# Gates by scans, units of head 1 woven into head 0's recurrence, a spread change of stage, and w2 loaded in two parts

**Profiler page.** The page is one execution under the profiler, slowest core; times in us unless marked ns, Lnnn a source line. Parts: engine busy times, 40 slices in busy tenths (PEclk is TensorE's granted clock), DMA queues, the critical chain, the costliest instruction groups (busy, mean ns, idle before and its releaser), DMA issues.

```text
span 1173.6 us, 19664 instructions; the slowest of 8 cores (1164.9 to 1173.6 us)
## 1 busy us (share of the span) xinstructions
PE 1057.5 (90%) x6830; PEld 589.6 (50%) x6830; DVE 460.9 (39%) x991; ACT 386.7 (33%) x832; POOL 89.1 (8%) x167
## 2 busy tenths in 40 slices
PE   1399899999999998989999689899879999999998
PEld 0144344444444444555666445555534458565655
DVE  0261112322112356824554456766653236322211
ACT  2242121001211135445345366766763123311100
POOL 3000000000000001010001021101101000000000
PEclk9999899999999999999999989999978999999999
DMA  9999668333744502233153271200077606988011
GB/s 171 234 157 168 110 92 148 61 52 70 132 72 83 99 18 37 41 78 90 37 109 82 74 110 45 64 11 28 10 131 122 116 1 109 163 153 165 6 55 54
DMA packets 31313, 104.43 MB, mean 89 GB/s; under 512 B 7988, under 2 KB 17332, under 8 KB 22900
## 3 DMA queue, kind: packets, MB, share of 16 engines
q0 software_dynamic: 16784, 81.60, 41.3%
q1 hardware_dynamic: 14436, 21.59, 5.6%
HBM read 173.22 MB, written 11.55 MB: 157 GB/s over the span
## 4 chain that ended last, share of the span: by engine, by line
PE 77%; DMA 8%; ACT 6%; DVE 4%; issue 4%; POOL 1%; another core or an unknown queue 0%; DVEq 0%; ACTq 0%; POOLq 0%
PE ps L929 13%; PE ps L1010 10%; PE ps L1049 9%; PE ps L1128 9%; PE ps L1430 7%; PE ps L1069 5%; DMA arena<-w_ada 4%; PE ps L1117 4%; DMA wring<-f1w 4%; PE ps L909 4%; PE ps L1112 4%; PE ps L1366 3%; ACT arena L1732 2%; PE ps L1340 2%; PE ps L1444 2%
## 5 line engine op out<-in xcount | busy, mean ns | idle before, releaser
L929 PE MATMUL ps<-hh,wring 128*128 128x512 bf16 x864 | 192.6, 383 | 0.0
L1861 DVE TENSOR_TENSOR arena<-arena,ps 128x512 bf16<-128x512 f32 (+1 forms) x110 | 69.5, 634 | 276.3 <-PE ps L929 173.9
L1522 ACT ACTIVATE arena<-ps 128x512 f32<-128x512 f32 (+1 forms) x110 | 60.9, 555 | 307.5 <-PE ps L929 197.6
L1128 PE MATMUL ps<-hh,wring 128*128 128x512 bf16 (+1 forms) x704 | 136.9, 343 | 5.3 <-ACT arena L1560 2.3
L929 PEld LDWEIGHTS ps<-hh,wring 128*128 128x128 bf16 x864 | 84.3, 99 | 106.6 <-issue 10.5
L1049 PE MATMUL ps<-hh,wring 128*128 128x512 bf16 (+1 forms) x704 | 114.9, 326 | 0.9 <-DVE arena L1861 0.9
L1010 PE MATMUL ps<-arena 128*128 128x512 bf16 x528 | 114.8, 379 | 0.0
L1128 PEld LDWEIGHTS ps<-hh,wring 128*128 128x128 bf16 x704 | 65.9, 98 | 62.2 <-issue 13.7
L1049 PEld LDWEIGHTS ps<-hh,wring 128*128 128x128 bf16 x704 | 68.8, 98 | 46.5 <-issue 1.4
L1010 PEld LDWEIGHTS ps<-arena 128*128 128x128 bf16 x528 | 51.6, 98 | 62.0 <-issue 0.4
L1117 PE MATMUL ps<-wring,hh 128*128 128x256 bf16 x576 | 69.9, 276 | 0.1
(11 more groups left out here) (244 smaller groups left out, 1270.6 us busy)
## 6 DMA issues: line engine op xcount, KB each, us to landing
arena<-w_ada POOLq DMA_DIRECT2D x18, 1024.0 KB, 18.4
wring<-w_ml POOLq DMA_DIRECT2D x14, 1024.0 KB, 8.8
wring<-f2w POOLq DMA_DIRECT2D x8, 1024.0 KB, 16.2
wring<-f1w POOLq DMA_DIRECT2D x6, 1024.0 KB, 15.5
arena<-w_mg POOLq DMA_DIRECT2D x6, 1024.0 KB, 25.6
arena<-f1w POOLq DMA_DIRECT2D x8, 704.0 KB, 49.1
arena<-f2w POOLq DMA_DIRECT2D x4, 1408.0 KB, 20.4
nC<-stage SPq DMA_DIRECT2D x16, 256.0 KB, 2.2
```

The costliest lines, as they stand in the source:

```text
L929: inst = E.matmul(ps[:, 0:n], wv[:, kc, j * 128:(j + 1) * 128], T.hh[:, g, kc, 0:n], start=(kc == 0), stop=(kc == KC - 1))
L1128: inst = E.matmul(ps[:, 0:w], wv[:, kc, c0:c0 + 128], hv(T, kc, t0, w), start=(kc == 0), stop=(kc == KC - 1))
L1861: V.tensor_tensor(dst, T.sil[idx % 2][:, 0:n], T.ps[2 * (idx % 3) + 1][:, 0:n], ALU.mult).then_inc(S.mul, 1)
```

**Timings so far.**

- time before, median of 3 runs: 1171.85 us (1171.83 to 1172.49)
- the profiled execution: time / span of its slowest core: 1175.4 us / 1173.6 us
- spans of the eight cores: 1164.9 to 1173.6 us
- busy over the span: PE, DVE, ACT, POOL: 1057.5 (90%), 460.9 (39%), 386.7 (33%), 89.1 us (8%)
- chain of waits, by engine: PE 77%, DMA 8%, ACT 6%, DVE 4%, issue 4%, POOL 1%
- 370 to 437 us: end of the first FFN: PE busy throughout
- 437 to 444 us: change of stage: PE busy 4.44 of 7.00 us, granted clock 0.76
- 444 to 505.8 us: units, gates' products, units, turn: PE busy 55.6 of 61.8 us
- 552 to 594 and 594 to 636 us: one head each, 17 units woven in: PE busy 39.2 of 42.0 us each

**Reference program.**

```python
h = x @ p['w_in'][l]                                    # q, k, v, o, gate and attention columns
hh = rmsnorm(x, g[0]) * (1 + m[1]) + m[0]               # m: silu(c) @ w_ada + b, nine vectors
x = x + 0.5 * m[2] * swiglu(hh, p['ffn1_w1'][l], p['ffn1_w3'][l], p['ffn1_w2'][l])
hh = rmsnorm(x, g[1]) * (1 + m[4]) + m[3]
y, ctx_out = token_mixer(hh, p, l, ctx)
x = x + m[5] * y
...
# in the mixer, for each head and direction, log_f = log_sigmoid(gate)
b = jnp.cumsum(fc, axis=-1)
log_d = jnp.where(tril, b[..., :, None] - b[..., None, :] + ic[..., None, :], -jnp.inf)
m_t = jnp.maximum(b + m[..., None], jnp.max(log_d, axis=-1))
dmat = jnp.exp(log_d - m_t[..., None])
s = jnp.einsum('bhtd,bhsd->bhts', qc, kc) * dmat
```

**Patch.**

- The prefix sums and prefix maxima of the gates, formerly shifted additions or maxima in 10, 8 and 2 x 8 steps, are one scan instruction each.
- The q and k units of head 1 move from ahead of the turn into the weave of head 0's recurrence.
- The `o` units run by block and group, the first four in banks of their own that come free before the last residual; the last norm's sums stand behind the first unit; ScalarE squares follow each pair of residuals; the scale and modulation of the group before are done in halves between residuals.
- The four quarters of w2 are loaded two and two, and three loads of w_ada stand ahead of the gate weights that they stood behind.

```diff
 def mixer_order():
     F = lambda us: [("F",) + u for u in us]
-    o = [("F", "o", c, g) for c in range(8) for g in range(2)]
-    out = o[:8] + [("GPX",), ("GPO",)] + o[8:] + F(of_head(0, "qkv")) + F(of_head(1, "qk")) + [("GTX",), ("GTO",)]
+    o = [("F", "o", c, g) for b in range(2) for g in range(2) for c in range(4 * b, 4 * b + 4)]
+    out = o[:8] + [("GPX",), ("GPO",)] + o[8:] + F(of_head(0, "qkv")) + F(of_head(1, "qk"))[:0] + [("GTX",), ("GTO",)]
     out += weave([("D", u, 0, d) for u in range(2) for d in range(2)], F(of_head(0, "x")))
     q0, k0, _ = attn_fills(0)
     first = [("F", "av", 0, i) for i in range(3)] + q0 + k0
-    rest = [F(of_head(1, "vx")), F(of_head(2, "qkvx")), F(of_head(3, "qkvx")), first]
+    rest = [F(of_head(1, "qkvx"))[0:], F(of_head(2, "qkvx")), F(of_head(3, "qkvx")), first]
     for h in range(4):
         out += weave(core_tokens(h), rest[h])
         out.append(("SQ", 2, h))
...
-def pool_w2_load(k, hf):
+def pool_w2_load(k, hf, quarters):
     G, T, S, I = k.nc.gpsimd, k.T, k.S, k.I
-    for q in range(4):
+    for q in quarters:
         if hf:
             G.wait_ge(S.o, 6 * (q + 1))
         G.dma_start(out=T.w2[:, q * 2816:(q + 1) * 2816], in_=I["f1w2"][hf, q]).then_inc(S.w2[q], 16)
-F1LOADS = ("g0", "a4", "g1", "a5", "w0", "g2", "a6", "a7", "a8", "g3", "a9", "a10", "a11", "g4", "w1", "a12", "a13",
-           "g5", "a14", "a15", "a16", "a17")
+F1LOADS = ("g0", "a4", "g1", "a5", "w0", "a6", "g2", "a7", "v0", "a8", "a9", "g3", "a10", "a11", "g4", "w1", "v1", "a12", "a13",
+           "a14", "g5", "a15", "a16", "a17")
...
+            pool_w2_load(k, n, (0, 1) if what[0] == "w" else (2, 3))
...
-            if hf == 1 and g > 0 and oc == 5:
+            if hf == 1 and g > 0 and oc == 2:
                 pe_norm(k, 3 + g - 1, 512)
-    pe_norm(k, 5, 512)
...
@@ -1096,14 +1095,15 @@
 def pe_fill(k, u):
     T, S, E = k.T, k.S, k.nc.tensor
     n = FILLS.index(u)
-    ps = T.ps[n % 2]
-    if n >= 2:
-        e, c = FILL_AT[FILLS[n - 2]]
+    ps = fill_bank(T, n)
+    if n >= 4:
+        e, c = FILL_AT[FILLS[n - 4 if n < 6 else n - 2]]
         E.wait_ge(S.pa if e == "A" else S.pv, c)
     else:
-        E.wait_ge(S.res, 48)
-        E.wait_ge(S.hh, 4 + n)
+        E.wait_ge(S.res, (43, 44, 46, 47)[n])
+    if n in (0, 4):
+        E.wait_ge(S.hh, 4 + n // 4)
     slot, val = RING[("ml", block_of(u))]
     wv = kcview(T.ring[slot], 512)
     E.wait_ge(S.wr[slot], val)
@@ -1129,9 +1129,15 @@
     inst.then_inc(S.pj, 1)
+def fill_bank(T, n):
+
+    return T.ps[(0, 1, 3, 4)[n] if n < 4 else n % 2]
+
+
 def pe_gates_others(k):
     T, S, E = k.T, k.S, k.nc.tensor
+    E.wait_ge(S.res, 48)
     E.wait_ge(S.hh, 6)
     E.wait_ge(S.g_wg, 16)
     pst = T.pst[0][:].bitcast(F32)
...
         if kind == "F":
+            if t[1:] == FILLS[1]:
+                pe_norm(k, 5, 512)
...
-def act_norm_squares(k, j, g, own, res=None):
+def act_norm_squares(k, j, g, own, res=None, parts=range(4), x1=None):
     T, S, A = k.T, k.S, k.nc.scalar
-    for i in range(4):
+    for i in parts:
+        if x1 is not None:
...
     act_norm_in(k, 1)
     act_ffn1(k)
     for g in range(3):
-        A.wait_ge(S.res, 24 + 8 * (g + 1))
-        act_norm_squares(k, 3 + g, g, False)
+        act_norm_squares(k, 3 + g, g, False, x1=24 + 8 * g)
         act_norm_root(k, 3 + g, 512)
     act_mixer(k)
...
-def dve_norm_scale(k, j, g, own):
+def dve_norm_scale(k, j, g, own, halves=(0, 1)):
     T, S, V = k.T, k.S, k.nc.vector
     V.wait_ge(S.nrt, j + 1)
+    a, b = 4 * halves[0], 4 * halves[-1] + 4
     for x, o, n in xpieces(T, g, own):
-        inst = V.tensor_tensor(T.hh[:, g, :, o:o + n], x[:], T.rstd[j % 2][:, o:o + n].unsqueeze(1).to_broadcast([128, KC, n]), ALU.mult)
-    inst.then_inc(S.nrx, 1)
-
...
             dve_residual(k, out, out % 6, oc, g, False, 0)
             out += 1
-            if hf == 1 and g > 0 and oc == 7:
-                dve_norm_scale(k, 3 + g - 1, g - 1, False)
-                dve_norm_mod(k, 3 + g - 1, g - 1, 512, 1)
+            if hf == 1 and g > 0 and oc in (3, 4):
+                dve_norm_scale(k, 3 + g - 1, g - 1, False, (oc - 3,))
+            if hf == 1 and g > 0 and oc in (5, 6):
+                dve_norm_mod(k, 3 + g - 1, g - 1, 512, 1, (oc - 5,))
     dve_norm_scale(k, 5, 2, False)
     dve_norm_mod(k, 5, 2, 512, 1)
...
-    src, sft, dst = 0, 1, 1
-    while sft < 768:
-        ch.wait()
-        ch.inc(V.tensor_tensor(X[dst], X[src], T.FX[src][:, 512 - sft:1280 - sft], ALU.add))
-        src, dst, sft = dst, 3 - dst, 2 * sft
-    P = T.FX[src]
+    ch.wait()
+    ch.inc(V.tensor_tensor_scan(X[1], T.onesf[0:64, 0:1].to_broadcast([64, 768]), X[0], 0.0, ALU.mult, ALU.add))
+    P = T.FX[1]
     ch.wait()
     ch.inc(V.tensor_copy(T.g1[:, 1:2], P[:, 1279:1280]))
     ch.wait()
...
     V.wait_ge(S.g_lo, 1)
-    src, sft, dst = 0, 1, 1
-    while sft < 256:
-        ch.inc(V.tensor_tensor(T.FO[dst][:, 128:384], T.FO[src][:, 128:384], T.FO[src][:, 128 - sft:384 - sft], ALU.add))
-        ch.wait()
-        src, dst, sft = dst, 3 - dst, 2 * sft
-    P = T.FO[src]
+    ch.inc(V.tensor_tensor_scan(T.FO[1][:, 128:384], T.onesf[0:64, 0:1].to_broadcast([64, 256]), T.FO[0][:, 128:384], 0.0, ALU.mult, ALU.add))
+    ch.wait()
+    P = T.FO[1]
     ch.inc(V.tensor_copy(T.g1[:, 8:9], P[:, 383:384]))
     ch.wait()
     ch.inc(V.scalar_tensor_tensor(out=P[32:64, 128:384], in0=T.FO[0][32:64, 128:384], scalar=T.g1[32:64, 8:9], in1=P[32:64, 128:384],
...
-    src, sft, dst = 0, 1, 1
-    while sft < 256:
-        ch.wait()
-        ch.inc(V.tensor_tensor(T.CO[dst][0:32, 128:384], T.CO[src][0:32, 128:384], T.CO[src][0:32, 128 - sft:384 - sft], ALU.max))
-        ch.inc(V.tensor_tensor(T.CO[dst][32:64, 128:384], T.CO[src][32:64, 128:384], T.CO[src][32:64, 128 + sft:384 + sft], ALU.max))
-        src, dst, sft = dst, 3 - dst, 2 * sft
     ch.wait()
-    U, R = T.CO[src][:, 128:384], T.CO[3 - src][:, 128:384]
+    fw, bw = T.CO[0][0:32, 128:384], T.CO[0][32:64, 383:127:-1]
+    ch.inc(V.tensor_tensor_scan(T.CO[1][0:32, 128:384], fw, fw, -3.0e38, ALU.max, ALU.max))
+    ch.inc(V.tensor_tensor_scan(T.CO[1][32:64, 383:127:-1], bw, bw, -3.0e38, ALU.max, ALU.max))
+    src = 1
+    ch.wait()
+    U, R = T.CO[src][:, 128:384], T.CO[2][:, 128:384]
     ch.inc(V.tensor_scalar(U, U, T.g1[:, 3:4], None, ALU.max))
     ch.wait()
...
```

More of the change, by code:

```diff
@@ L726, in pool_ffn1_loads @@
         else:
-            pool_w2_load(k, n)
+            pool_w2_load(k, n, (0, 1) if what[0] == "w" else (2, 3))
 def pool_w2f_load(k, q):
@@ L1469, in pe_program @@
     pe_ffn2(k)
-def act_norm_squares(k, j, g, own, res=None):
+def act_norm_squares(k, j, g, own, res=None, parts=range(4), x1=None):
     T, S, A = k.T, k.S, k.nc.scalar
-    for i in range(4):
+    for i in parts:
+        if x1 is not None:
+            A.wait_ge(S.res, x1 + 2 * (i + 1))
         sqv = T.sqb[i][:].rearrange("p (c n) -> p c n", c=2)
@@ L1786, in act_program, with dve_norm_mod @@
     act_ffn2(k)
-def dve_norm_scale(k, j, g, own):
+def dve_norm_scale(k, j, g, own, halves=(0, 1)):
     T, S, V = k.T, k.S, k.nc.vector
     V.wait_ge(S.nrt, j + 1)
+    a, b = 4 * halves[0], 4 * halves[-1] + 4
     for x, o, n in xpieces(T, g, own):
-        inst = V.tensor_tensor(T.hh[:, g, :, o:o + n], x[:], T.rstd[j % 2][:, o:o + n].unsqueeze(1).to_broadcast([128, KC, n]), ALU.mult)
-    inst.then_inc(S.nrx, 1)
-def dve_norm_mod(k, j, g, n, ni):
+        inst = V.tensor_tensor(T.hh[:, g, a:b, o:o + n], x[:, a:b, :], T.rstd[j % 2][:, o:o + n].unsqueeze(1).to_broadcast([128, b - a, n]), ALU.mult)
+    if halves[-1] == 1:
+        inst.then_inc(S.nrx, 1)
+def dve_norm_mod(k, j, g, n, ni, halves=(0, 1)):
     T, S, V = k.T, k.S, k.nc.vector
@@ L1805, in dve_norm_mod @@
     w = WHICH[g]
-    for kc in range(KC):
+    for kc in range(4 * halves[0], 4 * halves[-1] + 4):
         inst = V.tensor_scalar(T.hh[:, g, kc, 0:n], T.hh[:, g, kc, 0:n], T.modA[:, ni, kc, w:w + 1], T.modB[:, ni, kc, w:w + 1],
                                ALU.mult, ALU.add)
-    inst.then_inc(S.hh, 1)
+    if halves[-1] == 1:
+        inst.then_inc(S.hh, 1)
 def dve_norm_half(k, i):
```

**Outcome.** The edit saved 1.3% of the run time.

The changed kernel takes 1156.38 us (median of 4 runs, 1155.99 to 1158.0), timed beside the kernel before at 1171.84 us (median of 4 runs, 1170.37 to 1172.49). The ratio is 0.9872, 95% interval 0.9855 to 0.9890: 15.5 us, or 1.3%, faster. The profiled execution of it took 1158.0 us; its slowest core spans 1156.9 us, and the eight cores lie between 1152.2 and 1156.9 us, where they lay between 1164.9 and 1173.6 us.

A forecast was written before the change was run, and what follows sets the result against it. Where the change acts, TensorE was taken to set the pace, except in a few gaps. The terms 10 + 6.5 + 1 - 4 gave 13.5 us of gain, so 1158.4 us, range 1152 to 1165.

The forecast's parts named there:

- The loads: First FFN half: both TensorE waits for w_ada (7.4 us) and about 3 us of slow products gone, 10 us gained.
- The change of stage: Last FFN products to the gates' products, 18.5 us: units start at once, norm 5 ends near 449, about 6.5 us gained.
- The scans: Gates' chain on VectorE: four scans take a few us, gain nothing alone, but cover the turn's 11 us move forward.
- The units and the turn: Head 1's eight units fill head 0's recurrence, 1 us gained; a new wait at the turn, 4 us lost.
- the new wait at the turn: At the turn: ScalarE starts table load and exponentials only after evicting the last unit; with a slower start behind, 4 us lost.
- The weave: Head 0's recurrence: head 1's eight units cost there nearly what they cost ahead of it, 1 us gained.

**Why the prediction came out right, and where it did not.**

The gain of 15.5 us has two causes of like size, and everything else nearly cancels. The first is the order of the loads in the first FFN: with that order alone put back, the kernel lost 7.4 us. The second is the spread change of stage from the first FFN to the mixer: with that alone put back, it lost 7.3 us. Differences between two such times are good to about 3 us; the stretches of the traces, 7.0 us for the loads and 6.0 and 1 us for the change of stage in the median of the eight cores, say the same.

**The loads.** The prediction took both of TensorE's waits for w_ada (7.4 us on the slowest core) and about 3 us of slow products behind them for gone, 10 us. The waits are gone on every core. On the core that was slowest before, the stretch fell from 272.8 to 261.3 us, 11.5 us; in the median core it fell by 7.0 us, and putting the order back cost 7.4 us. The term was read from one core whose waits were among the longest of the eight, and so it came out some 3 us above what the kernel lost when the order was put back: with the waits away another core sets the time. The mechanism was named only in part. The prediction credited the place ahead of the gate weights and the two later quarters of w2 together; with w2 loaded whole again but w_ada kept ahead of the gate weights, no core waited (the load landed in 13.7 to 18.1 us and has about 22). So the place ahead of the gate weights is enough by itself. The two quarters held the load up too, by 4 to 9 us; whether their split alone would have done was not tried.

**The change of stage.** Forecast 6.5 us between the last FFN product and the gates' products; it measures 6.0 us in the median core, from 19.0 to 12.9, and another 1 us further on, where the new order of the o units shortens a wait behind ScalarE's logarithms of the gates. The reading that the last norm would be done just as the gates want it was right to 0.43 us.

**The scans.** Forecast as worth nothing by themselves, but as cover for the earlier turn (the transposes that bring the finished gates into columns). The four take 3.8 us. With the shifted steps put back, the kernel stood 0.7 us behind, and the trace shows 1.3 us in the second half of the turn. The cover was hardly needed: of the 18 us that the scans save on VectorE, all but about 1 us lay in slack even with the turn 9 us closer.

**The units and the turn.** This is the step that was mis-sized. The prediction gave the weaving of head 1's q and k units into head 0's recurrence 1 us of gain and the new wait at the turn a loss of 4 us, 3 us lost in all; together they measured about nothing. The wait was sized well: TensorE waits 3.4 us on every core, and the turn takes 0.6 us longer at the lower clock behind it; issuing the two exponentials earlier brought 3.4 us back in the time and about 4 us in the traces. The weave was sized too low. With the units ahead of the turn, the stretch behind it took 153.3 us, and with them woven in 160.7 us, 7.4 us for units that cost 11.1 us ahead of the turn (44.8 less 37.1 us, and the 3.4 us of waiting that the 37.1 hold): 3.7 us gained where 1 us was forecast. The prediction said that the units cost in the recurrence nearly what they cost ahead of it. They did not, because they fill gaps: to the same unit of the next head TensorE stood idle for 3.6 us without them and for 0.8 us with them, which is 2.8 of the 3.7 us; where the rest comes from was not traced.

So the sum of 13.5 us lies 2 us under the measured 15.5 us, and it is luck that it lies so near: some 3 us too much for the loads stand against 3 us too little for the units and the turn. Half a microsecond too much for the change of stage stands against about 1 us from the order of the o units, which no term held. About 1 us by which the median core now reaches the fifth block earlier is within what that point differs from core to core, and it is not shown to belong to the change.

**What to carry to other kernels.**

Where loads share a queue, order them by the time at which they are wanted, not by kind: a block of 1024 KB went from 22.6 to 29.6 us down to 7.8 to 10.5 us when four loads that are wanted later, two of 768 KB and two of 704 KB, were put behind it. When a stage of the pipeline is moved forward, look at what ran under the work that is taken from ahead of it: here a table load and two exponentials of ScalarE came to light as a wait of 3.4 us and took all that the denser recurrence had gained, and issuing them three units earlier took the wait away. Size a wait that differs from core to core by the other cores as well, because the gain ends at the next slowest.

**What the runs showed of the hardware.**

A short wait costs more than its length, by the clock. In the changed kernel TensorE waits 3.36 us ahead of the first seven transposes of the turn and 2.63 us ahead of the second seven. From the first transpose to the first unit behind the turn, 474.35 to 478.87 us, its granted clock is 0.50, which is the lower level of 1.2 GHz; over the next 7 us it is still 0.61, and each group of seven transposes takes 0.98 us. With head 1's units ahead of the turn, and likewise with the two exponentials issued earlier, only the second wait is there. The clock is then 1.00 from the first transpose to the first unit (485.18 to 489.01 us and 470.71 to 474.55 us) and 0.76 over the next 7 us, the two groups of transposes take 0.65 and 0.62 us, and the turn takes 3.8 us instead of 4.4.

A scan in float32 costs VectorE 1.75 us for 768 elements and 0.68 us for 256, about 2.1 ns an element over the two; the maximum runs as fast backwards as forwards (0.68 us each, 32 x 256). An addition over the same 64 x 768 takes 0.95 us, so the scan is already cheaper than two shifted steps.
